# Score matmuls and PV matmuls of the attention loop: from one group after the other to one by one in turn

## The chip, the cores and the metric

The kernel runs on the 8 NeuronCores of one Trainium2 chip. Each core computes one element of the batch (8 sequences) with the same program and the same weights, and nothing passes between the cores. The metric is the device time of the slowest core, in microseconds (us).

## What is computed

Four layers, each with two token mixers side by side. What matters here is the attention branch:

```python
def dilated_pattern(q, k, v, slopes, window, dilation):
    ...
    s = jnp.einsum('bhrnqd,bhrnkd->bhrnqk', qb, kw) * (Dh ** -0.5)
    s = s - slopes[None, :, None, None, None, None] * (dist * dilation).astype(jnp.float32)
    s = jnp.where(valid[None, None, None], s, NEG_INF)
    m = jnp.max(s, axis=-1)
    p = jnp.exp(s - m[..., None])
    l = jnp.sum(p, axis=-1)
    o = jnp.einsum('bhrnqk,bhrnkd->bhrnqd', p, vw) / l[..., None]
...
def reference(x, g_norm, w_in, w_s, b_s, g_v, w_proj_a, w_proj_b, w_out, g_final):
    for layer in range(DEPTH):
        h = rmsnorm(x, g_norm[layer])
        proj = h @ w_in[layer]
        a_u, a_v, a_gate, q, k, v, b_gate, gate_logits = jnp.split(proj, splits, axis=-1)
        y_a = chunked_spatial_gating(...) * jax.nn.silu(a_gate)
        y_b = dilated_attention(q, k, v) * jax.nn.silu(b_gate)
        g_a, g_b = jnp.split(jax.nn.sigmoid(gate_logits), N_BRANCHES, axis=-1)
        merged = g_a * (y_a @ w_proj_a[layer]) + g_b * (y_b @ w_proj_b[layer])
        x = x + merged @ w_out[layer]
    return rmsnorm(x, g_final)
```

A sequence has 2048 positions, 16 heads of 64 channels, and three patterns of (window, dilation): (128, 1), (512, 4), (2048, 16). The three share one sum of numerators and denominators.

## The kernel before

The program is recorded first and emitted after: every operation is given to `P.op` (or a DMA to `P.dma`) with the buffers it reads and writes. The recorder appends it to the list of its engine and works out which semaphores it must wait for. The order in which the calls are made is the order on each engine; nothing reorders them later. All matmuls but the transposes are recorded on one line, L241; activations on L246, element-wise operations on L252, copies out of PSUM on L255.

A layer begins with the norm, then the V projection, whose result goes to DRAM (`vd`, 192 columns per pair of heads: 64 of V, 64 ones, 64 of V, so that a PV matmul yields numerators and denominators at once). Then come attention, the gate of branch B, a merge, the spatial gating of branch A (eight groups; in each a bias matmul of 1 row and 512 columns precedes four matmuls of 128x128), a second merge and the output projection.

Attention walks over eight head pairs, called heads 0 to 7 here (`hp`), and in each over four blocks of 512 queries (`b`). A block has ten score tasks: for each of the two heads of the pair (`hh`) two of dilation 1, two of dilation 4 and one of dilation 16.

- A score task has 4 matmuls of 128 columns (fewer in block 0), or for dilation 16 (`s3_fn`) 16 matmuls of 32 columns. Their weights are 64 rows of K (one head's channels, partitions 0 to 63 or 64 to 127) by 128 columns. They write one of the PSUM banks 4 to 7 (`ps4` to `ps7`, the task's number modulo 4). ScalarE takes the exponential of the bank, VectorE multiplies it by the mask.
- The task's PV part (`pv_fn`) has 4 matmuls of 128 columns, or 16 of 32. Their weights are 128 rows (keys) by 128 columns (V and ones), and they add into banks 0 to 3 (`ps0` to `ps3`). Dilations 4 and 16 write the bank with a stride of 4 or 16 columns.
- After a block's last task `norm_fn` divides numerators by denominators: three ScalarE operations and two VectorE operations.
- The Q and K projections of the next head are spread in between as tasks without a PV part (`qk_item`): 8 matmuls of 128 rows and 512 columns, after every fifth task, two per block. Head 7 has none.

A step of the loop (L541 to L554) issues the scores of task t and then the PV of task t-3. The first score of a step waits for ScalarE (the bank must be read out), the first PV for VectorE (the mask):

```python
tk["s"](tk)            # step t: scores, exponential, mask of task t
...
tk = tasks[t - SKEW]
tk["pv"](tk)           # then the PV of task t - 3
for f in tk["after"]:
    f()                # then division, loads of V
```

The V tiles of the next head are loaded by SP (`load_v0` early in a head, `load_v12` after the PV of its last task; L404, L409, L412); weights are loaded by POOL into four slots (L289).

Of the kernel before, what the change touches and what calls it, by code (L numbers as in the profile page):

```python
# [22 lines left out]
class Prog:  # L23
    ENG = ("pe", "act", "dve", "pool", "sp")

    def __init__(self, nc):
        self.nc = nc
        self.ins = {e: [] for e in self.ENG}
        self.lw = {}
        self.rd = {}  # L30
        self.groups = {}
        self.known = {e: {} for e in self.ENG}

    def _collect(self, eng, reads, writes):
        deps = {}

        def add(t):
            src, val = t
            if deps.get(src, -1) < val:
                deps[src] = val  # L40

        for k in reads:
            t = self.lw.get(k)
            if t is not None:
                add(t)
        for k in writes:
            t = self.lw.get(k)
            if t is not None:
                add(t)
            r = self.rd.get(k)  # L50
            if r:
                for src, val in r.items():
                    add((src, val))
        waits = []
        kn = self.known[eng]
        for src, val in deps.items():
            if src == ("e", "pe") and eng == "pe":
                continue
            if kn.get(src, -1) >= val:
                continue  # L60
            kn[src] = val
            waits.append((src, val))
            if src[0] == "e":
                self.ins[src[1]][val]["signal"] = True
        return waits
# [9 lines left out]
                r[src] = val  # L75

    def op(self, eng, fn, reads=(), writes=()):
        waits = self._collect(eng, reads, writes)
        idx = len(self.ins[eng])
        self.ins[eng].append(dict(fn=fn, waits=waits, signal=False, dma=None))  # L80
        self._update((("e", eng), idx), reads, writes)

    def dma(self, queue, group, fn, reads=(), writes=()):
        gk = ("dg", group)
        waits = self._collect(queue, tuple(reads), tuple(writes) + (gk,))
        cnt = self.groups.get(group, 0) + 16
        self.groups[group] = cnt
        self.ins[queue].append(dict(fn=fn, waits=waits, signal=False, dma=group))
        self._update((("d", group), cnt), tuple(reads), tuple(writes) + (gk,))
# [85 lines left out]
def build(l0, l1, final):  # L175
# [18 lines left out]
    P = Prog(nc)  # L194
# [56 lines left out]
    def tt(out, in0, in1, op, reads, writes, eng="dve"):  # L251
        P.op(eng, lambda e: e.tensor_tensor(out=out, in0=in0, in1=in1, op=op), reads, writes)  # L252
# [56 lines left out]
    for i in range(16):  # L309
        xs = XS[i % 8]  # L310
        P.dma("sp", "xs%d" % (i % 8), lambda e, xs=xs, i=i: e.dma_start(out=xs.ap, in_=x_d[i * 128:(i + 1) * 128, :]),  # L311
              writes=xs.k())
        for half in range(2):
            bank = (i * 2 + half) % 2
            for c4 in range(4):
# [3 lines left out]
                    reads=xs.k(ct * 128, (ct + 1) * 128) + IDT.k(), writes=psk(bank))  # L319
# [37 lines left out]
    for l in range(l0, l1):  # L357
# [3 lines left out]
              writes=WST.k())  # L361
# [15 lines left out]
        for i in range(16):  # L377
# [10 lines left out]
            for hb in range(2):  # L388
# [8 lines left out]
                reads=vst.k(), writes=tuple(("vd", hp_, i) for hp_ in range(8)))  # L397
# [142 lines left out]

        SKEW = 3  # L541
        for t in range(len(tasks) + SKEW):
            if t < len(tasks):
                tk = tasks[t]
                tk["sb"] = 4 + t % 4
                tk["pt"] = PT[t % 5]
                for f in tk["before"]:
                    f()
                tk["s"](tk)
            if t >= SKEW:  # L550
                tk = tasks[t - SKEW]
                tk["pv"](tk)
                for f in tk["after"]:
                    f()  # L554

        ti = [0]
        for j in range(4):
# [180 lines left out]
    for i in range(16):  # L738
        os_ = OS[i % 8]
        for half in range(2):  # L740
# [8 lines left out]
            else:  # L749
                act(os_.ap[:, 512:1024], PS[bank][:, :], AF.Copy, psk(bank), os_.k(512, 1024))  # L750
        P.dma("sp", "os%d" % (i % 8), lambda e, os_=os_, i=i: e.dma_start(out=out_d[i * 128:(i + 1) * 128, :], in_=os_.ap),
              reads=os_.k(), writes=(("out", i),))
# [23 lines left out]
def _prog(l0, l1, final):  # L776
    key = (l0, l1, final)
    if key not in _PROGS:
        _PROGS[key] = build(l0, l1, final)
    return _PROGS[key]  # L780
# [29 lines left out]
```

How the kernel before makes its waits and increments, by code:

```python
            def run(e, eng):  # L111
                for ins in self.ins[e]:
                    for src, val in ins["waits"]:
                        v = cnts[src[1]][val] if src[0] == "e" else val
                        eng.wait_ge(sems[src], v)
                    r = ins["fn"](eng)
                    if ins["dma"] is not None:
                        r.then_inc(sems[("d", ins["dma"])], 16)
                    elif ins["signal"]:
                        r.then_inc(sems[("e", e)], 1)
                if e == "sp":
                    for g in final_waits:
                        eng.wait_ge(sems[("d", g)], self.groups[g])
```

## Time and profile before

| | |
|---|---|
| median of 2 runs | 4726.24 us (4719.53 and 4732.95) |
| the profiled execution | 4733.41 us |
| span of its slowest core (core 5) | 4731.8 us |
| spans of the eight cores | 4680.9 to 4731.8 us |
| mean granted TensorE clock of core 5 | 0.895 |
| TensorE busy with matmuls | 4335.5 us, 92% |
| VectorE, ScalarE busy | 1820.8 us, 38%; 1742.0 us, 37% |

The span runs from the first to the last instruction of the slowest core. PE is TensorE, PEld its weight loads, which are a row of their own, since a load can run beside a matmul; DVE is VectorE, ACT is ScalarE. The granted clock (PEclk) is a share of 2.4 GHz: 1.0 or 0.5 at any moment, between them as a mean over a stretch. The timeline joins instructions of one engine into a row as long as they follow each other without idle time of 0.15 us or more; a new row shows that idle time in brackets.

### The profile page before, as it was taken

What the parts mean: (1) busy time and instruction counts of PE and PEld (TensorE: products, weight loads), DVE (VectorE), ACT (ScalarE), POOL (GpSimd) and SP (SyncE); (2) the same over time, 40 slices, a digit from 0 to 9 for tenths busy, and PEclk for the clock granted to TensorE, in tenths of its full rate; (3) what the DMA queues carried; (4) which work ended last, traced back from release to release, by engine and by line L of the source; (5) the groups of instructions that cost most, each with busy time, mean ns of one, the idle gap of its engine ahead of it and who ended that gap; (6) DMA issues with size and microseconds to landing.
All of it is one profiled execution on the core that took longest, in us unless ns stands there. A gap on an engine that the chain in (4) does not pass through costs nothing.

```text
span 4731.8 us, 83658 instructions; the slowest of 8 cores (4680.9 to 4731.8 us)
## 1 busy us (share of the span) xinstructions
PE 4335.5 (92%) x31168; PEld 2514.0 (53%) x31168; DVE 1820.8 (38%) x3273; ACT 1742.0 (37%) x3085; POOL 170.4 (4%) x200
## 2 busy tenths in 40 slices
PE   5988899999888999999979999999988999999997
PEld 3655554644455655464455555555436555646443
DVE  3344432353434443244334444224443444322434
ACT  3344442421234444142124545323222545524212
POOL 0000000000000000000000000000000000000000
PEclk7888879999898887999988887899998888799998
DMA  4412212223142112222323221122223221122222
GB/s 121 87 45 47 50 28 39 38 37 41 51 91 50 29 42 37 33 40 41 39 71 64 50 50 44 21 34 41 41 36 99 50 50 43 31 36 36 30 34 80
DMA packets 417621, 227.95 MB, mean 48 GB/s; under 512 B 203344, under 2 KB 404432, under 8 KB 417232
## 3 DMA queue, kind: packets, MB, share of 16 engines
q0 software_dynamic: 199808, 100.68, 16.7%
q1 hardware_dynamic: 217424, 121.93, 8.8%
q8 instruction: 262, 4.29, 0.4%
q14 instruction: 127, 1.04, 0.1%
HBM read 289.71 MB, written 33.55 MB: 68 GB/s over the span
## 4 chain that ended last, share of the span: by engine, by line
PE 83%; DMA 8%; ACT 4%; issue 2%; DVE 2%; SPq 1%; ACTq 0%; DVEq 0%; POOL 0%; POOLq 0%
PE ps L241 82%; DMA arena<-vd 5%; ACT arena L246 4%; DMA arena<-w_in 2%; DMA arena<-x 1%; DVE arena L252 1%; DVE arena L366 0%; SPq L409 0%; DVE arena L337 0%; PE ps L744 0%; PE ps L372 0%; SPq L311 0%; ACT L246 0%; ACTq L115 0%; DVE arena L733 0%
## 5 line engine op out<-in xcount | busy, mean ns | idle before, releaser
L241 PE MATMUL ps<-arena 128*128 128x512 bf16 (+5 forms) x30880 | 4289.0, 302 | 323.3 <-DMA arena<-vd 131.5
L241 PEld LDWEIGHTS ps<-arena 128*128 128x128 bf16 (+1 forms) x30880 | 2474.7, 112 | 2136.1 <-issue 854.8
L246 ACT ACTIVATE arena<-ps 128x512 bf16<-128x512 f32 (+2 forms) x2400 | 1386.0, 595 | 2601.3 <-PE ps L241 2290.4
L252 DVE TENSOR_TENSOR arena<-arena 128x512 bf16<-128x512 bf16 (+1 forms) x1600 | 709.9, 456 | 1059.0 <-ACT arena L246 1032.0
L252 DVE TENSOR_TENSOR arena<-ps,arena 128x512 bf16<-128x512 f32 (+3 forms) x800 | 534.9, 674 | 1140.5 <-PE ps L241 906.8
L255 DVE CAST arena<-ps 128x512 bf16<-128x512 f32 x320 | 221.4, 692 | 475.9 <-PE ps L241 472.9
L246 ACT ACTIVATE arena<-arena 128x512 bf16<-128x512 f32 (+4 forms) x528 | 261.0, 527 | 301.6 <-PE ps L241 196.2
L289 POOL DMA_DIRECT2D arena<-w_in x144 | 126.3, 879 | 3274.9 <-PE ps L241 3257.8
L680 DVE SCALAR_TENSOR_TENSOR arena<-arena,ps 128x512 bf16<-128x512 bf16 x128 | 88.1, 688 | 87.5 <-ACT arena L246 86.9
L366 DVE SCALAR_TENSOR_TENSOR arena<-arena 128x512 bf16<-128x512 f32 x128 | 86.2, 745 | 28.6 <-ACT arena L246 28.6
L683 DVE SCALAR_TENSOR_TENSOR arena<-arena 128x512 bf16<-128x512 bf16 x128 | 88.6, 692 | 13.7 <-DVE arena L680 0.5
L248 ACT ACTIVATE arena<-arena 128x1024 bf16<-128x1024 f32 x64 | 67.7, 1057 | 6.1
L246 ACT ACT_TABLE_LOAD x29 | 37.2, 1283 | 71.9 <-PE ps L241 48.0
L317 PE MATMUL ps<-arena 128*128 128x128 f32 x128 | 21.6, 319 | 28.0 <-DMA arena<-x 25.5
L255 DVE COPY arena<-ps 128x512 f32<-128x512 f32 x32 | 22.0, 691 | 41.4 <-PE ps L317 37.2
L372 PE MATMUL ps<-arena 128*128 128x128 f32 x32 | 10.0, 428 | 29.2 <-DVE arena L252 29.2
L289 POOL DMA_DIRECT2D arena<-w_pb x16 | 14.0, 873 | 562.0 <-PE ps L241 562.0
L317 PEld LDWEIGHTS ps<-arena 128*128 128x128 f32 x128 | 16.8, 164 | 32.4 <-issue 32.2
L638 DVE TENSOR_SCALAR arena<-arena 128x1024 bf16<-128x1024 bf16 x64 | 28.6, 484 | 11.4 <-ACT arena L246 8.0
L289 POOL DMA_DIRECT2D arena<-w_pa x16 | 14.0, 873 | 401.0 <-PE ps L241 401.0
L337 DVE TENSOR_SCALAR arena<-ps 128x512 f32<-128x512 f32 x20 | 13.8, 692 | 34.6 <-PE ps L241 34.6
L733 DVE SCALAR_TENSOR_TENSOR arena<-arena 128x512 f32<-128x512 f32 x32 | 21.6, 745 | 7.5 <-ACT arena L246 7.5
(14 smaller groups left out, 74.3 us busy)
## 6 DMA issues: line engine op xcount, KB each, us to landing
arena<-w_in POOLq DMA_DIRECT2D x144, 512.0 KB, 6.4
arena<-vd SPq DMA_DIRECT2D x96, 768.0 KB, 8.1
vd<-arena SPq DMA_DIRECT2D x64, 384.0 KB, 2.3
arena<-x SPq DMA_DIRECT2D x16, 512.0 KB, 15.6
arena<-w_pb POOLq DMA_DIRECT2D x16, 512.0 KB, 5.7
arena<-w_pa POOLq DMA_DIRECT2D x16, 512.0 KB, 5.6
arena<-w_o POOLq DMA_DIRECT2D x16, 512.0 KB, 6.6
out<-arena SPq DMA_DIRECT2D x16, 512.0 KB, 5.3
```

Of the source, the lines that this page charges most:

```text
L241: P.op("pe", lambda e: e.matmul(out, lhsT=lhsT, rhs=rhs, start=start, stop=stop, skip_group_check=True), reads, writes)
L246: P.op("act", lambda e: e.activation(out=out, in_=in_, func=func, scale=scale), reads, writes)
L248: P.op("act", lambda e: e.activation(out=out, in_=in_, func=func, scale=scale, accum_out=accum_out), reads, writes)
L252: P.op(eng, lambda e: e.tensor_tensor(out=out, in0=in0, in1=in1, op=op), reads, writes)
L255: P.op(eng, lambda e: e.tensor_copy(out=out, in_=in_), reads, writes)
L289: P.dma("pool", "w%d" % (i % NSLOT), lambda e: e.dma_start(out=slot.ap, in_=src), reads=(), writes=slot.k())
L317: P.op("pe", lambda e, bank=bank, c4=c4, xs=xs, ct=ct: e.transpose(PS[bank][:, c4 * 128:(c4 + 1) * 128], xs.ap[:, ct * 128:(ct + 1) * 128] ...
L366: P.op("dve", lambda e, ct=ct, s=s, rs=rs, l=l: e.scalar_tensor_tensor(out=HT.ap[:, ct, s * 512:(s + 1) * 512], in0=XT.ap[:, ct, s * 512:( ...
L638: P.op("dve", lambda e, c=c: e.tensor_scalar(out=VN[:, :, c, :], in0=VN[:, :, c, :], scalar1=SSQ.ap[:, c:c + 1], scalar2=None, op0=ALU.mul ...
L680: P.op("dve", lambda e, sgt=sgt, s=s: e.scalar_tensor_tensor(out=sgt.ap, in0=sgt.ap, scalar=1.0, in1=PS[gbk[s]][:, :], op0=ALU.add, op1=AL ...
L683: P.op("dve", lambda e, sgt=sgt, uus=uus: e.scalar_tensor_tensor(out=uus, in0=uus, scalar=0.5, in1=sgt.ap, op0=ALU.mult, op1=ALU.mult), uu ...
L733: P.op("dve", lambda e, ct=ct, s=s, rs=rs: e.scalar_tensor_tensor(out=XT.ap[:, ct, s * 512:(s + 1) * 512], in0=XT.ap[:, ct, s * 512:(s + 1 ...
```

## The change

The recorder gets a second mode: while `P.defer` holds a list, operations are appended to that list instead of to an engine. A step collects the score task's operations (`dA`) and the PV part's (`dB`), then records the score task's matmuls and the PV matmuls in turn, in proportion to their numbers and the score task first. After them come the score task's other operations (exponential, mask, or the copy of a projection), then the hooks (`norm_fn`, loads of V), as before.

```diff
+        self.defer = None
+
+    def replay(self, ent):
+        if ent[0] == "op":
+            self.op(*ent[1:])
+        else:
+            self.dma(*ent[1:])
...
     def op(self, eng, fn, reads=(), writes=()):
+        if self.defer is not None:
+            self.defer.append(("op", eng, fn, tuple(reads), tuple(writes)))
+            return
...
         for t in range(len(tasks) + SKEW):
+            dA, dB, hooks = [], [], []
...
+                P.defer = dA
                 tk["s"](tk)
+                P.defer = None
             if t >= SKEW:
                 tk = tasks[t - SKEW]
+                P.defer = dB
                 tk["pv"](tk)
-                for f in tk["after"]:
-                    f()
+                P.defer = None
+                hooks = tk["after"]
+            a_pe = [e_ for e_ in dA if e_[0] == "op" and e_[1] == "pe"]
+            a_rest = [e_ for e_ in dA if not (e_[0] == "op" and e_[1] == "pe")]
+            na, nb, ia, ib = len(a_pe), len(dB), 0, 0
+            while ia < na or ib < nb:
+                if ib >= nb or (ia < na and ia * nb <= ib * na):
+                    P.replay(a_pe[ia])
+                    ia += 1
+                else:
+                    P.replay(dB[ib])
+                    ib += 1
+            for e_ in a_rest:
+                P.replay(e_)
+            for f in hooks:
+                f()
```

The built order of TensorE shows it. Here are two steps without a projection, in the first head of layer 0; `ps4` and `ps5` take scores, `ps2` and `ps3` PV, and the brackets name the engine whose semaphore an instruction waits for. Before:

```order
L241 MATMUL ps4<-arena 128x128 [waits s_act]
L241 MATMUL ps4<-arena 128x128 x3
L241 MATMUL ps2<-arena 128x128 [waits s_dve]
L241 MATMUL ps2<-arena 128x128 x3
L241 MATMUL ps5<-arena 128x128 [waits s_act]
L241 MATMUL ps5<-arena 128x128 x3
L241 MATMUL ps3<-arena 128x128 [waits s_dve]
L241 MATMUL ps3<-arena 128x128 x3
```

and the same place now:

```order
L254 MATMUL ps4<-arena 128x128 [waits s_act]
L254 MATMUL ps2<-arena 128x128 [waits s_dve]
L254 MATMUL ps4<-arena 128x128
L254 MATMUL ps2<-arena 128x128
L254 MATMUL ps4<-arena 128x128
L254 MATMUL ps2<-arena 128x128
L254 MATMUL ps4<-arena 128x128
L254 MATMUL ps2<-arena 128x128
L254 MATMUL ps5<-arena 128x128 [waits s_act]
L254 MATMUL ps3<-arena 128x128 [waits s_dve]
L254 MATMUL ps5<-arena 128x128
L254 MATMUL ps3<-arena 128x128
```

The matmuls and their waits are the same; groups of four have become single matmuls in turn.

A little later on TensorE, past the end of the block: a score step and a projection step (`ps5`, 512 columns) with the PV of the next block, whose mask VectorE computes after the division. Before:

```order
L241 MATMUL ps4<-arena 128x128 [waits s_act]
L241 MATMUL ps4<-arena 128x128 x3
L241 MATMUL ps1<-arena 128x128 [waits s_dve]
L241 MATMUL ps1<-arena 128x128 x3
L241 MATMUL ps5<-arena 128x512 [waits s_act]
L241 MATMUL ps5<-arena 128x512 x7
L241 MATMUL ps0<-arena 128x128 [waits s_dve]
L241 MATMUL ps0<-arena 128x128 x3
```

and the projection step now:

```order
L254 MATMUL ps5<-arena 128x512 [waits s_act]
L254 MATMUL ps0<-arena 128x128 [waits s_dve]
L254 MATMUL ps5<-arena 128x512 x2
L254 MATMUL ps0<-arena 128x128
L254 MATMUL ps5<-arena 128x512 x2
L254 MATMUL ps0<-arena 128x128
L254 MATMUL ps5<-arena 128x512 x2
L254 MATMUL ps0<-arena 128x128
L254 MATMUL ps5<-arena 128x512
```

The PV that waits for VectorE stood behind all eight projection matmuls and stands behind the first of them now. The sequences of ScalarE, VectorE, POOL and SP are the same in both programs.

## Rows read from the trace of the kernel before

**Rows 1.** The page's head: span, busy time of each engine.
```profile
span 4731.8 us, 83658 instructions; the slowest of 8 cores (4680.9 to 4731.8 us)
...
PE 4335.5 (92%) x31168; PEld 2514.0 (53%) x31168; DVE 1820.8 (38%) x3273; ACT 1742.0 (37%) x3085; POOL 170.4 (4%) x200
```
**Rows 2.** Windows: the four attention stretches, and a projection stretch (TensorE alone).
```profile
core 5: us, PE busy (x) PEld busy (x) DVE busy (x) ACT busy (x) POOL busy (x), PEclk, DMA share, GB/s
175.04:682.70 507.66, 449.98 (x4386) 293.85 (x4386) 212.61 (x439) 246.93 (x457) 7.00 (x8) 0.83 0.21 43
1338.42:1841.90 503.48, 458.99 (x4387) 298.08 (x4387) 212.79 (x439) 246.91 (x456) 6.99 (x8) 0.81 0.20 44
2497.01:2988.68 491.67, 453.61 (x4386) 295.69 (x4386) 212.79 (x439) 246.87 (x456) 7.00 (x8) 0.83 0.20 44
3643.68:4134.44 490.76, 452.10 (x4386) 295.36 (x4386) 212.80 (x439) 247.00 (x457) 7.00 (x8) 0.83 0.19 43
...
700.00:840.00 140.00, 140.00 (x650) 1.00 0.29 38
```
**Rows 3.** Waits of the whole run: who waited for whom, total, times, longest.
```profile
PE ps L241 <- DMA arena<-vd: 131.5, 28, 7.9
...
PE ps L241 <- ACT arena L246: 73.0, 77, 4.3
...
PE ps L241 <- DVE arena L252: 45.6, 102, 1.8
```
**Rows 4.** Timeline of weight loads, spatial gating of layer 0.
```profile
941.62 0.42 PEld L241 LDWEIGHTS ps<-arena 128*128 128x128 bf16 x5 [0.23 <-issue]
942.27 0.42 PEld L241 LDWEIGHTS ps<-arena 128*128 128x128 bf16 x5 [0.23 <-issue]
942.92 0.42 PEld L241 LDWEIGHTS ps<-arena 128*128 128x128 bf16 x5 [0.23 <-issue]
```
**Rows 5.** Timeline of weight loads, head 7 of layer 0.
```profile
641.84 0.34 PEld L241 LDWEIGHTS ps<-arena 64*128 64x128 bf16 x4 [0.20 <-issue]
642.37 0.35 PEld L241 LDWEIGHTS ps<-arena 128*128 128x128 bf16 x4 [0.20 <-issue]
...
644.02 0.35 PEld L241 LDWEIGHTS ps<-arena 64*128 64x128 bf16 x4 [0.20 <-issue]
...
648.87 0.35 PEld L241 LDWEIGHTS ps<-arena 64*128 64x128 bf16 x4 [0.41 <-issue]
```
**Rows 6.** Timeline of weight loads, head 2 of layer 0.
```profile
345.05 0.66 PEld L241 LDWEIGHTS ps<-arena 64*128 64x128 bf16 x8 [0.21 <-issue]
345.92 2.59 PEld L241 LDWEIGHTS ps<-arena 64*128 64x128 bf16 x35 [0.21 <-issue]
```
**Rows 7.** Windows: two blocks of head 2, layer 0; two of head 7, layer 1.
```profile
329.85:343.62 13.77, 13.48 (x145) 9.01 (x144) 6.83 (x14) 7.35 (x13) 0.00 (x0) 1.00 0.01 2
343.62:357.39 13.77, 13.46 (x146) 8.99 (x144) 6.83 (x14) 8.04 (x15) 0.87 (x1) 1.00 0.30 39
...
1796.87:1810.77 13.90, 13.90 (x125) 9.53 (x125) 5.45 (x12) 7.84 (x14) 0.00 (x0) 0.50 0.01 1
1810.77:1825.51 14.74, 14.74 (x129) 10.36 (x129) 5.59 (x13) 7.67 (x13) 0.00 (x0) 0.50 0.01 2
```
**Rows 8.** Windows: heads 1, 2 and 7 of layer 1.
```profile
1391.81:1456.88 65.07, 57.74 (x560) 37.16 (x557) 27.34 (x57) 31.10 (x59) 0.87 (x1) 0.84 0.21 46
1456.88:1518.34 61.46, 55.96 (x560) 36.19 (x557) 27.35 (x57) 31.10 (x59) 0.87 (x1) 0.89 0.22 49
...
1780.99:1839.03 58.04, 51.73 (x474) 35.98 (x472) 21.83 (x48) 29.66 (x51) 0.87 (x1) 0.54 0.18 38
```
**Rows 9.** Timeline: TensorE behind a projection at a block's end.
```profile
321.63 0.59 PE L241 MATMUL ps<-arena 128*128 128x128 bf16 x5 [0.58 <-DVE arena L252]
```
**Rows 10.** Timeline: a load of V tiles and the matmuls that waited for it.
```profile
298.73 2.28 SPq L412 DMA_DIRECT2D arena<-vd  x1
...
307.44 13.60 PE L241 MATMUL ps<-arena 128*128 128x32 bf16 x122 [4.42 <-DMA arena<-vd]
```

More of the change, by code:

```diff
@@ L83, in dma @@
     def dma(self, queue, group, fn, reads=(), writes=()):
+        if self.defer is not None:
+            self.defer.append(("dma", queue, group, fn, tuple(reads), tuple(writes)))
+            return
         gk = ("dg", group)
```

## The prediction, made before the changed kernel ran

> **What bounds the kernel now.** I read the page's head first. TensorE's matmul row covers 92% of the span and no other engine reaches 40% [rows 1], so what stretches TensorE's own stream stretches the kernel. Next the windows by stage. The four attention stretches, one per layer, take 507.66, 503.48, 491.67 and 490.76 us, 1993.6 us together, with TensorE busy for 91% of them; the granted clock is 0.81 to 0.83 there and 1.00 in the projection stretch that follows [rows 2]. The change touches nothing else. Then the waits: in the whole run TensorE waited 131.5 us for the V tiles, 73.0 us for ScalarE and 45.6 us for VectorE [rows 3]. Attention is therefore not held by other engines: its score and PV instructions follow each other with their semaphores already satisfied, and its time is the price of the instructions in their order. So the question is what one order costs against the other.
>
> The timeline of weight loads answers it. In the gating stage four matmuls of 128 rows and 128 columns alternate with one bias matmul of 1 row and 512 columns. A new row of the timeline begins every 0.65 us, always at the return to 128 rows, with 0.23 us of idle ahead of it [rows 4]. These five matmuls stream 1024 columns. In the projection stretch 650 matmuls of 512 columns take 140.00 us, 0.215 us each [rows 2], so 1024 columns need 0.43 us. The remaining 0.22 us belong to two changes between a low and a full row count: 0.11 us each. In the last head of layer 0, at a granted clock of 0.5, the score matmuls (64 rows) and the PV matmuls (128 rows) come in fours, and every four begins a new row with 0.20 us or more of idle: from 641.84 to 644.02 four groups take 2.18 us, 0.545 each [rows 5]. Their 512 columns are 0.427 us at 1.2 GHz, so a change costs 0.12 us there too. At full clock the idle before the score group shows in the same way [rows 6]. Whenever TensorE goes from 64-row to 128-row weights or back, the next weights are not loaded ahead, and about 0.11 us (full clock) or 0.12 us (half) are lost.
>
> **The change part by part.** Nothing is added or removed: every engine but TensorE keeps its sequence, and TensorE has the same 31,168 matmuls. What moves is the order inside a step. Today a step issues 4 score matmuls, then 4 PV matmuls: two changes of row count. Afterwards it issues score, PV, score, PV and so on: eight. Where one of the two has 16 matmuls and the other 4, there are eight as well, since the one with more is cut into four parts. A projection (128 rows) against PV changes nothing. Over the program, as counted in the built order, the changes go from 2,088 to 7,400: 5,312 more. With 4 layers of 8 heads of 4 blocks there are 128 blocks, so 41.5 more in each.
>
> *Price of a block now.* Two blocks of head 2 in layer 0 ran wholly at full clock: 13.77 us each. Two of head 7 in layer 1, which has no projections, ran wholly at half: 13.90 and 14.74 us, mean 14.3 [rows 7]. A block's 16 projection matmuls cost 3.4 us at full clock and 16 x 512/1.2 = 6.8 us at half, so a block with projections is 13.8 us at full clock and 21.1 us at half.
>
> *Price of a block afterwards.* 41.5 x 0.11 = 4.6 us at full clock: 18.4 us. 41.5 x 0.12 = 5.0 us at half: 26.1 us, and 19.3 us in head 7. Unknown is whether one isolated matmul pays the same as the last of four. The bias matmul, alone among others, pays in full in both directions [rows 4]; strided PV groups at half clock show 0.41 us of idle instead of 0.20 [rows 5], which might shrink for one alone or return for each. I take the 0.11 and 0.12, with 0.08 and 0.16 as ends.
>
> *The clock.* In layer 1 heads 1 and 2 had 0.84 and 0.89, and head 7, scores and PV without projections, 0.54 [rows 8]. Taking off the V waits and head 7 (16 x 14.3 = 229 us), the other 112 blocks average (1993.6 - 131.5 - 229)/112 = 14.6 us, a tenth of the way from 13.8 to 21.1. Afterwards the stretches of scores and PV between two projections grow from 10.3 to 14.9 us per block while the projections stay at 3.4, so the heads come nearer to what head 7 is now. Neither end is shown: the mix could stay (19.2 us a block) or all could run at half (26.1). I take the middle of 18.4 and 26.1, 22.25 us.
>
> *Waits.* At the end of a block the division (three ScalarE and two VectorE operations) delays the masks of the following tasks. Today TensorE meets that delay after a step's eight projection matmuls and still waits 0.58 us for VectorE [rows 9]. Afterwards the waiting PV is the second instruction of that step, with seven projections (7 x 0.215 = 1.5 us) queued behind it. Against this, the two score steps before grow by 6 x 0.11 = 0.66 us each. Net +0.2 us a block at full clock, nothing at half: with half of the blocks, +11 us. Ends: 0, and 1.5 us x 112 = 168 us. The mask's ordinary latency stays hidden: it has two whole steps. The V tiles: TensorE waited 4.42 us at 307.44 for a load issued at 298.73 [rows 10], 28 such waits [rows 3]. Two growing steps lie between issue and need, so each shrinks by about 1.3 us: 131.5 - 36 = 95 us. Ends: no gain, and all gone.
>
> *Sum.* 112 x 22.25 = 2492, + 16 x 19.3 = 309, + 11, + 95 = 2907 us of attention against 1993.6: +913 us. The profiled execution took 4733.4 us (span 4731.8), 7 us over the median of the two runs shown, 4726.2. So 4733 + 913 = 5646, and about 5640 on the median's scale.
>
> **The rivals.** *A, the clock mix stays.* 112 x 19.2 + 309 + 11 + 95 = 2565, +571: about 5300 us. For it: outside the V waits TensorE never stands still for microseconds, only for tenths. Against: in head 7 that is just as true, and the clock lay at half.
>
> *B, all of attention at half.* 112 x 26.1 + 309 + 95 = 3327, +1333: about 6060 us. For it: head 7. Against: the projections themselves, eight long matmuls in a row of steps, stay, and in the projection stage the clock is 1.00 [rows 2].
>
> *C, not slower.* In the attention order of before, every change of row count coincides with a semaphore wait, since a step's first score waits for ScalarE and its first PV for VectorE. If the lost 0.11 us belong to the waiting instruction and not to the row count, the 5,312 new changes cost nothing, as the waits stay at 4,904. Then scores would fill the gaps of the strided PV writes: of the 0.87 us of one such step [rows 6], 0.43 us is streaming and 0.22 us the two changes, which leaves some 0.2 us to fill; over three such steps a block, 128 x 0.6 = 77 us at most, and with the half of it 4690 us. It decides below 95/5312 = 18 ns per change. Against: in the gating rows the return to 128 rows has no wait in the program and is just as late. That the weights are not loaded ahead at a change of row count is what the idle in rows 4 and 5 shows. The Trainium skill, "TensorE: Matmul & The Clock Gate", in "What happens when you issue a matmul", says that TensorE pulls weight loads ahead of running matmuls into a background buffer; by it alone the interleaved order would lose nothing, and C would hold. The trace disagrees at these places. "TensorEngine Tiling (Array Packing)" of the same skill, under "Key Properties", says that a change of tiling mode drains TensorE, which agrees with the 0.23 us of idle; no price is given there.
>
> **How the numbers follow.** The forecast, near 5640 us, has 0.63; A, near 5300, 0.18; B, near 6060, 0.15; C, near 4690, 0.04. Within the forecast, 0.08 to 0.16 us per change is -190 to +240 us, and the clock a fifth of the way to either side is +-170 us. The range of 5380 to 5930 takes in most of that and leaves out the ends of A and B and all of C. A measurement of this kernel tells about 2% from no change, 95 us. Faster by more than that: 0.01, from C's end. Within 2%: 0.03, the rest of C. Slower: 0.96, all the others.
>
> **What would show it.** In the changed profile the attention stretches should take about 720 us each, the rest of the span nothing more. The weight loads of scores and PV should no longer join into fours: idle before nearly each, though the timeline shows only those long enough. The granted clock in heads 0 to 6 should be 0.6 to 0.75 instead of 0.8 to 0.9. The wait of TensorE for the V tiles should fall below 131.5 us, that for VectorE should rise. The prediction is wrong if two scores and PV pairs pass in the time of four matmuls of one kind, if the clock rises, or if the time comes out of another stage.

## The result and the profile after

The changed kernel is slower: a median of 5663.92 us, where the kernel before, timed beside it, has 4753.18 us; the ratio is 1.188, with a 95% interval of 1.183 to 1.193. Executions in which the cores of one die ran at a lower clock are in the medians and left out of the ratios; where a kernel below had none or only one free of that, spans of cores of the other die are given.

The head of the page of the changed kernel, and the slice row of the granted clock:

```profile
span 5642.7 us, 83626 instructions; the slowest of 8 cores (5590.4 to 5642.7 us)
...
PE 5322.2 (94%) x31168; PEld 2815.2 (50%) x31168; DVE 1822.3 (32%) x3273; ACT 1771.7 (31%) x3085; POOL 170.3 (3%) x200
...
PEclk8766667999876666899986666699998666669998
```

The number of matmuls is that of [rows 1], and VectorE has the same busy time. TensorE's busy time rose by 987 us, the span by 910.9 us. The clock row shows four troughs of 6, one for each layer's attention. Now the windows of the changed kernel: four attention stretches, and a projection stretch. The columns are those of [rows 2].

```profile
core 7: us, PE busy (x) PEld busy (x) DVE busy (x) ACT busy (x) POOL busy (x), PEclk, DMA share, GB/s
172.27:915.01 742.74, 703.13 (x4388) 372.11 (x4388) 213.01 (x439) 254.92 (x457) 7.00 (x8) 0.64 0.15 30
1575.26:2295.57 720.31, 700.98 (x4386) 370.27 (x4386) 213.09 (x439) 254.43 (x456) 7.00 (x8) 0.64 0.14 31
2950.98:3668.51 717.53, 695.92 (x4386) 369.36 (x4386) 213.09 (x439) 254.11 (x456) 6.99 (x8) 0.65 0.14 30
4324.51:5043.23 718.72, 697.75 (x4386) 369.73 (x4386) 213.28 (x439) 254.64 (x456) 6.99 (x8) 0.65 0.14 30
930.00:1070.00 140.00, 140.00 (x650) 63.50 (x649) 30.02 (x53) 33.04 (x55) 8.60 (x10) 1.00 0.31 38
```

Attention takes 2899.3 us instead of 1993.6: 905.7 of the span's 910.9 us. The projection stretch has its 650 matmuls in 140.00 us at clock 1.00 as in [rows 2]. The granted clock of attention fell from 0.81-0.83 to 0.64-0.65. Between the two levels that is a share of (1 - PEclk) x 2 at the lower one: 34 to 38% of the time before, 70 to 72% after.

Two blocks of head 2 and two of head 7, and heads 1, 2 and 7, all of layer 1 (answering to [rows 7] and [rows 8]):

```profile
1799.86:1824.10 24.24, 24.19 (x146) 12.49 (x145) 6.83 (x14) 7.56 (x13) 0.00 (x0) 0.64 0.00 1
1824.10:1848.13 24.03, 23.94 (x147) 12.43 (x145) 6.83 (x14) 9.51 (x19) 0.87 (x1) 0.64 0.17 23
...
2230.86:2250.35 19.49, 19.49 (x126) 10.50 (x125) 5.54 (x12) 7.67 (x14) 0.00 (x0) 0.50 0.00 1
2250.35:2271.76 21.41, 21.41 (x129) 11.28 (x129) 5.63 (x12) 7.78 (x14) 0.00 (x0) 0.50 0.00 1
...
1663.86:1756.00 92.14, 90.22 (x559) 47.01 (x557) 27.34 (x56) 32.15 (x58) 0.87 (x1) 0.65 0.14 32
1756.00:1848.13 92.13, 90.45 (x559) 47.00 (x557) 27.33 (x56) 32.15 (x58) 0.87 (x1) 0.65 0.15 32
2213.35:2292.60 79.25, 74.94 (x476) 40.57 (x475) 22.52 (x48) 30.16 (x51) 0.87 (x1) 0.52 0.13 28
```

Head 7 is the place to read the price of the order alone, because its clock hardly moved: 0.54 before, 0.52 now. It went from 58.04 to 79.25 us. The built order has 202 more changes of row count in each head 7, so 21.21 / 202 = 0.105 us each. TensorE's busy time in it grew by more, 74.94 - 51.73 = 23.21 us or 0.115 us each, while its idle time shrank by 2.00 us. So the busy row holds the price of the changes as well as the streaming of columns. In heads 1 and 2 the clock moved as well (0.84 and 0.89 to 0.65), and they lose 27.1 and 30.7 us.

The weight loads of a score task and a PV part, dilation 4, head 7 of layer 1:

```profile
2246.47 0.33 PEld L254 LDWEIGHTS ps<-arena 64*128 64x128 bf16 x2 [0.22 <-issue]
2247.02 0.33 PEld L254 LDWEIGHTS ps<-arena 64*128 64x128 bf16 x2 [0.22 <-issue]
...
2248.68 0.33 PEld L254 LDWEIGHTS ps<-arena 64*128 64x128 bf16 x2 [0.22 <-issue]
```

In [rows 5] fours stood here; now a row holds one pair, score and PV, and 0.22 us of idle stands ahead of every pair. A pair takes 0.55 us; its 256 columns would be 0.213 us at 1.2 GHz. The rest, 0.34 us, is not the two changes alone, since the PV of dilation 4 writes its bank with a stride. In the kernel before, head 7 of layer 0, a score group and a strided PV group were:

```profile
647.34 0.35 PEld L241 LDWEIGHTS ps<-arena 64*128 64x128 bf16 x4 [0.20 <-issue]
647.90 0.56 PEld L241 LDWEIGHTS ps<-arena 128*128 128x128 bf16 x4 [0.21 <-issue]
```

The next group begins at 648.87, after 0.41 us of idle [rows 5]. So four pairs took 1.53 us (647.34 to 648.87) with two changes, and take 2.21 us now (2246.47 to 2248.68) with eight: 0.68 / 6 = 0.113 us for each change more. The strided write cost about 0.1 us per PV matmul there already, by 0.97 us for its group where a dense one has 0.55 [rows 5], and it still does. At full clock a step of this kind took 0.87 us before [rows 6]. In the changed kernel, where the clock was 1.00 for a moment, a window that holds four such pairs, with two matmuls cut by its edges:

```profile
333.38:334.88 1.50, 1.50 (x10) 0.76 (x9) 0.05 (x1) 0.60 (x1) 0.00 (x0) 1.00 0.00 0
```

That is 0.63 / 6 = 0.105 us per change, so the price is nearly the same at either level of the clock.

The waits of the changed kernel (who, for whom, total, times, longest):

```profile
PE ps L254 <- ACT arena L259: 73.6, 76, 4.3
...
PE ps L254 <- DMA arena<-vd: 47.0, 19, 7.6
PE ps L254 <- DVE arena L265: 44.4, 81, 1.4
```

Against [rows 3] the V tiles' wait fell by 84.5 us, the one for ScalarE stayed, and the one for VectorE stayed too, at 44.4 after 45.6.

### The profile page after: what moved, and what is told of

Its sections match the earlier page's. It is cut to its first block, busy times and chain, and to the rows that moved or that the text cites. A ratio compares the mean times of both kernels' runs of the same rounds, so it can differ in the third digit from the quotient of the medians.

```text
span 5642.7 us, 83626 instructions; the slowest of 8 cores (5590.4 to 5642.7 us)
## 1 busy us (share of the span) xinstructions
PE 5322.2 (94%) x31168; PEld 2815.2 (50%) x31168; DVE 1822.3 (32%) x3273; ACT 1771.7 (31%) x3085; POOL 170.3 (3%) x200
## 4 chain that ended last, share of the span: by engine, by line
PE 88%; DMA 6%; ACT 2%; issue 2%; DVE 1%; SPq 0%; ACTq 0%; POOL 0%; DVEq 0%; POOLq 0%
PE ps L254 88%; DMA arena<-vd 3%; ACT arena L259 2%; DMA arena<-w_in 2%; DMA arena<-x 1%; DVE arena L265 1%; DVE arena L379 0%; DVE arena L350 0%; SPq L422 0%; PE ps L775 0%; DMA out<-arena 0%; PE ps L385 0%; ACT L259 0%; DVE arena L268 0%; SPq L324 0%
## 5 line engine op out<-in xcount | busy, mean ns | idle before, releaser
L254 PE MATMUL ps<-arena 128*128 128x512 bf16 (+5 forms) x30880 | 5272.2, 316 | 249.1 <-ACT arena L259 73.6
L254 PEld LDWEIGHTS ps<-arena 128*128 128x128 bf16 (+1 forms) x30880 | 2773.3, 114 | 2746.4 <-issue 1110.8
L259 ACT ACTIVATE arena<-ps 128x512 bf16<-128x512 f32 (+2 forms) x2400 | 1413.1, 595 | 3476.9 <-PE ps L254 3387.0
L265 DVE TENSOR_TENSOR arena<-arena 128x512 bf16<-128x512 bf16 (+1 forms) x1600 | 711.4, 456 | 1504.5 <-ACT arena L259 1484.6
L265 DVE TENSOR_TENSOR arena<-ps,arena 128x512 bf16<-128x512 f32 (+3 forms) x800 | 535.0, 674 | 1139.4 <-PE ps L254 932.2
```

Source lines behind the costliest of these rows:

```text
L254: P.op("pe", lambda e: e.matmul(out, lhsT=lhsT, rhs=rhs, start=start, stop=stop, skip_group_check=True), reads, writes)
L259: P.op("act", lambda e: e.activation(out=out, in_=in_, func=func, scale=scale), reads, writes)
```

## The experiments

After the result two theories stood. R: each change of row count costs about 0.11 us, and the slower stream also takes the clock down. B, the rival: the loss belongs to the order itself, one accumulation bank after the other and a PV that stands early behind its semaphore, whatever the row counts. Later W was added: the early place of the waiting PV costs a share of its own.

**rows128_turn: the changed order, all matmuls of one row count.**

```diff
-mm(PS[sb][...], kt.ap[pb:pb + 64, kcur], qt.ap[pb:pb + 64, qsl],
+mm(PS[sb][...], kt.ap[:, kcur], qt.ap[:, qsl],
```

(the same for `kprev` and in `s3_fn`)

> The changed order, one score and one PV in turn, with score matmuls over all 128 rows (both heads' channels summed, so the scores are not the reference's). Theory R, the row count: an interleaved matmul is dear only because its row count differs from the one before. There is no such change left in attention, neither the 5312 new ones nor the 2088 old ones: 2088 x 0.11 = 230 us are saved against the kernel before, and the clock rises with it: 4400 to 4550 us. Theory B, the turns themselves: TensorE loses the time because successive matmuls go to different PSUM banks, or because the waiting PV stands second in its step and the exponential starts later. All of that is still there: 5500 to 5700 us.

Measured: 4777.4 us at its lowest, spans of 4737 to 4776 us on eight cores, clock 0.907. That is neither number. The 5,312 changes no longer cost what they did, but something else does. Its waits, then a row of its weight loads and a row of its matmuls in core 7:

```profile
PE ps L254 <- DVE arena L265: 337.6, 263, 2.6
...
PE ps L254 <- DMA arena<-vd: 73.3, 24, 6.0
```

```profile
1500.97 1.74 PEld L254 LDWEIGHTS ps<-arena 128*128 128x128 bf16 x28 [0.47 <-issue]
...
1505.19 9.18 PE L254 MATMUL ps<-arena 128*128 128x128 bf16 x78 [2.15 <-DVE arena L265]
```

28 loads of scores and PV in turn run in 1.74 us, 0.062 us each, without idle between them: with equal row counts the turn leaves no gap. A little later TensorE stands for 2.15 us, until VectorE (L265) releases it. The wait for VectorE is 337.6 us in all instead of 45.6.

**rows128_group: the same edit in the order of before.**

> The order of before, four scores and then four PV, with the same 128-row score matmuls (scores not the reference's). Theory R: no change of row count here either, so the same time as in turn, within 1%: 4400 to 4550 us. Theory B: the order of before has few turns, so it stays near the kernel before, 4650 to 4800 us, and some 900 us below the same kernel in turn.

Measured: 4494.59 us, ratio 0.948 (0.946 to 0.951), clock 0.94. R's number, though in part by luck: the 240 us won are what 2,088 changes cost at 0.115 us, but 100 us of new waits for VectorE and a gain by the clock (0.895 to 0.94) lie in them as well. Even the few changes of the kernel before cost it 5%; without them VectorE becomes late at block ends:

```profile
PE ps L241 <- DVE arena L252: 145.8, 142, 2.7
```

Full-height scores are no dearer than 64-row ones: in [rows 5] four loads with 64 rows and four with 128 last 0.34 to 0.35 us alike. So the row count of an instruction does not matter here, only its change. The order and its waits are those of the kernel before, so the price does not belong to the semaphore waits either, as rival C had it.

**twos: the changed kernel, but two scores, then two PVs, in turn** (3,680 changes instead of 7,400).

```diff
-                    P.replay(a_pe[ia])
-                    ia += 1
+                    for e_ in a_pe[ia:ia + 2]:
+                        P.replay(e_)
+                    ia += 2
```

(the same for `dB`)

> Two scores, two PV, two scores, two PV: 3680 changes of row count in the built order, 1592 more than before, where one by one has 5312 more. Theory R: the loss goes with the number of changes, (5664 - 4753) x 1592/5312 = 273 us, so about 5030 us (4950 to 5100; less if the clock keeps up). Theory W, the early wait: the waiting PV stands third instead of fifth in its step and the scores still end late, so most of the loss remains: 5400 us or more.

Measured: 5227.82 us at its lowest, ratio 1.104 (1.100 to 1.108), clock 0.838. Both expectations are missed. The 1,592 changes, 30% of the 5,312, should have left 0.11 x 1,592 = 175 us and some clock; it lost nearly 500. The wait for VectorE says where to look:

```profile
PE ps L254 <- DVE arena L265: 194.7, 178, 2.0
```

**head7_turn: the new order in head 7 alone** (808 more changes, at a clock that was already low).

```diff
-                if ib >= nb or (ia < na and ia * nb <= ib * na):
+                if ib >= nb or (ia < na and (t < 336 or ia * nb <= ib * na)):
```

> One by one only in the last head of each layer, where there are no projections and the clock is at half in both kernels; the other heads in the order of before. 808 more changes of row count than before. Theory R, a price per change that is paid at either clock: 808 x 0.12 = 97 us, read from the two traces 4 x (79 - 58) = 84 us: 4830 to 4860 us, the head at 79 us instead of 58. Theory K, the clock alone makes the loss and the changes are nearly free: the clock cannot fall further there, so below 4780 us.

Measured: ratio 1.0165 (1.014 to 1.019), 4811.44 us at its lowest. Head 7 of layer 1, in core 2:

```profile
core 2: us, PE busy (x) PEld busy (x) DVE busy (x) ACT busy (x) POOL busy (x), PEclk, DMA share, GB/s
...
1791.83:1872.50 80.67, 74.97 (x478) 40.67 (x476) 22.25 (x48) 31.15 (x55) 0.88 (x1) 0.53 0.13 27
```

Against 58.04 us in [rows 8], at a clock of 0.54 there and 0.53 here, 22.63 / 202 = 0.112 us per change, and 0.115 by TensorE's busy time (74.97 against 51.73 us): the price nearly by itself. Four such heads are 90 us; the whole kernel lost some 78 (0.0165 x 4735, the time of the kernel before in the executions that the ratios count; 66 to 90 by the interval), so 0.08 to 0.11 us per change, a little under R's range and above its rival's.

**rows128_turn_pg: rows128_turn, with the projections of a step ahead of its PV, as before the change.**

```diff
-                if ib >= nb or (ia < na and ia * nb <= ib * na):
+                if ib >= nb or (ia < na and (na == 8 or ia * nb <= ib * na)):
```

(8 matmuls has only a projection task)

> 128-row scores in turn with PV (scores not the reference's), but in a step with a projection the eight projection matmuls come first and the PV after, as in the kernel before. Theory RW: once the row count is the same, a turn costs nothing, and the 285 us between turn and group were the wait of a PV that stands second in a projection step (TensorE's wait for VectorE was 337.6 us in turn and 145.8 grouped). Then this is the grouped kernel again: 4470 to 4560 us, the wait for VectorE near 146 us. Theory B, that turns between score and PV banks cost something of themselves or that the exponentials start too late: near 4750 us.

Measured: 4520.3 us at its lowest, clock 0.942; in the profiled execution spans of 4493 to 4510 us on cores 0 to 3. That is within 26 us (0.6%) of rows128_group (4494.59), with every score and PV in turn: at most 26 / 5,312, about 5 ns, for each turn more. So the first half of B is refuted. Its second half holds for the projection steps: there the early place of the PV costs about 260 us (4777.4 against 4520.3). In core 3:

```profile
PE ps L254 <- DVE arena L265: 169.9, 247, 2.6
```

**twos_pg: twos, with the same rule for projections.**

> Two and two as in the run twos, but with projections grouped, 3680 changes of row count as there. Theory RW: the early wait goes (194.7 us for VectorE in twos against 45.6 before), so 5228 - 150 = about 5080 us; by changes alone 5030. Theory W' that the wait is only filled by another: 5180 us or more.

Measured: spans of 4923 to 4944 us on cores 4 to 7, clock 0.88; under both expectations. In core 5:

```profile
PE ps L254 <- DMA arena<-vd: 94.0, 27, 5.6
...
PE ps L254 <- DVE arena L265: 56.3, 133, 2.0
```

The wait for VectorE fell by 138 us, that for the V tiles rose by 43 (51.4 to 94.0), and the span fell by 290, with the clock up from 0.838 to 0.88. What is left over before, some 210 us in the profiled cores (4943.7 - 4731.8), is 0.13 us for each of the 1,592 extra changes, clock included. W holds, at a higher price than it was given.

**turn_pg: the changed kernel with the rule for projections and nothing else** (7,400 changes as before).

> The changed kernel, but with projection steps grouped: 7400 changes of row count as there, the waiting PV behind eight projections as in the kernel before. Theory RW: in the changed kernel the early wait is hidden by its slow steps (44.4 us for VectorE, 45.6 before), so nothing is to be had: 5580 to 5680 us. Theory W: the early wait is part of the loss: 5500 us or less.

Measured: 5562.54 us, ratio 1.176 (1.170 to 1.183), between the two expectations. In the full change the early place is worth some 57 to 72 us: 57 by the ratios (0.012 of 4735, where the two intervals touch, so the size is rough), 72 by the profiled spans (5642.7 and 5570.2 us). The view by operation and shape (busy, mean ns | idle before) of turn_pg, then of the kernel before:

```profile
L254 PE MATMUL ps<-arena 128*128 128x512 bf16 x10400 | 2723.6, 425 | 115.7 <-ACT arena L259 73.5 <-DMA arena<-w_in 40.4
L254 PE MATMUL ps<-arena 128*128 128x128 bf16 x4288 | 1103.2, 294 | 17.6 <-DVE arena L265 17.6
```

```profile
L241 PE MATMUL ps<-arena 128*128 128x512 bf16 x10400 | 2449.0, 394 | 120.4 <-ACT arena L246 73.0 <-DMA arena<-w_in 45.3
L241 PE MATMUL ps<-arena 128*128 128x128 bf16 x4288 | 615.8, 286 | 45.6 <-DVE arena L252 45.6
```

The matmuls of 512 columns are the same instructions in the same groups in these two kernels, and still took 275 us longer, 273 of it in the attention stretches: that is what the lower clock costs the projections that lie between scores and PV. And the wait for VectorE, 17.6 us here, is 44.4 in the changed kernel: longer steps hid the mask better, the early place gave it back.

**mirror: fewer changes.** Each step first issues the part that has the row count just used, which leaves 1,496 changes; PV goes ahead of projections.

```diff
+            parts = [a_pe, dB]
+            if rows == 128 or (a_pe and tk_rows == 128):
+                parts = [dB, a_pe]
```

> Groups as before, but each step issues first the part whose row count is the one just used (PV first after PV or a projection, scores first after scores): 1496 changes of row count instead of 2088. Theory R: 592 x 0.115 = 68 us less and a little by the clock, less what an earlier wait for the mask takes: 4620 to 4700 us. Theory N, that the changes of the order of before are hidden behind its waits for semaphores: no difference, 4735 us and above.

Measured: 4902.8 us at its lowest; in the profiled execution spans of 4875 to 4911 us on cores 4 to 7. The expectation is missed: it is slower than before with fewer changes. In core 5:

```profile
PE ps L254 <- DVE arena L265: 341.2, 141, 3.2
```

The PV stood ahead of the projections here too; the next run takes that away.

**mirror_pg: mirror, with projections first.**

```diff
-            if rows == 128 or (a_pe and tk_rows == 128):
+            if rows == 128 and not (a_pe and tk_rows == 128):
```

> As mirror, 1496 changes of row count, but a projection step issues its projection matmuls first and the PV after, as in the kernel before. Theory RW: mirror lost by the wait for VectorE alone (342.3 us against 45.6) and by the clock that fell with it; with that wait near 50 to 150 us the 592 saved changes show: 4620 to 4720 us. Theory N: the changes of the order of before cost nothing there, so 4735 us or more even with the wait gone.

Measured: 4631.65 us at its lowest, median 4659.29, ratio 0.982 (0.972 to 0.991), clock 0.917. The time is as expected, and theory N is refuted: some 85 us were won (0.018 x 4735; 40 to 130 by the interval), where 592 changes fewer are 65 us at 0.11. But the agreement in size says little, since the wait for VectorE is 144.8 us here, 99 more than before, and the clock rose from 0.895 to 0.917; the run does not part these three.

**padq: no changes, with the reference's scores.** VectorE copies the Q of a block into two buffers of 128 rows, zero in the other head's 64, one block ahead; scores then take 128 rows of K. It has 272 more VectorE operations (256 copies, 16 fillings with zeros), and the order of before on TensorE. The buffers lie in a place whose own load therefore comes after attention.

```diff
+                tcopy(QZ.ap[hh * 64:hh * 64 + 64, i_, :], src.ap[hh * 64:hh * 64 + 64, b_ * 512:(b_ + 1) * 512],
...
-mm(PS[sb][...], kt.ap[pb:pb + 64, kcur], qt.ap[pb:pb + 64, qsl],
+mm(PS[sb][...], kt.ap[:, kcur], qz[hh][:, ql],
```

> The order of before, with all computation kept: Q of a block is copied by VectorE into two buffers, one per head of the pair, whose other 64 rows are zero, and scores run over 128 rows. No change of row count is left in attention. Theory R: the time of the 128-row kernel in the order of before, 4492 us, plus what 256 copies of 64 x 512 cost where VectorE is waited for: 4490 to 4570 us, 0.95 to 0.965 of before. Theory Z, that the full-height scores were fast there for another reason (their data), or that the copies delay the masks: 4650 us or more.

Measured: 4502.05 us at its lowest, ratio 0.953 (0.946 to 0.959). As expected; what is left is again the mask at block ends:

```profile
PE ps L242 <- DVE arena L253: 140.1, 124, 2.7
```

**padq_skew4: padq with the PV four steps behind its scores** (`SKEW = 4`).

> The kernel with zero-padded Q (no change of row count), PV four steps after its scores instead of three. Without the changes the steps are short and TensorE waits 140.1 us for VectorE's masks at the blocks' ends. One step more of slack is about 0.6 to 0.9 us for each of 128 blocks: 60 to 110 us less, 4390 to 4450 us, ratio 0.93 to 0.94. If the masks are late by a fixed rate of VectorE instead, the wait stays: 4480 to 4520 us.

Measured: 4396.01 us at its lowest, ratio 0.931 (0.921 to 0.940), as expected: the fastest version, ahead of both kernels. The wait for VectorE and one attention stretch (core 5):

```profile
PE ps L242 <- DVE arena L253: 16.6, 43, 1.3
```

```profile
1250.75:1656.46 405.71, 369.20 (x4390) 303.98 (x4391) 226.54 (x501) 246.87 (x458) 7.00 (x8) 0.94 0.24 52
```

124 us of wait gone, 121 us of span (4515.2 to 4394.4). The stretch of a layer is 406 us, where the kernel before has 503 in the same layer [rows 2].

## Why the prediction was right, and where it was not

The total, 5640 us against 5663.92, was right, and for the main reason given. That it came so near is in part luck: the clock's term was a middle that no row supported, and two terms beside the main one were off in ways that cancelled.

*What bounds the kernel.* Right. Nothing outside attention moved, and no engine but TensorE.

*0.11 us per change of row count.* Right: 0.105 us in head 7 of the changed kernel and 0.112 in head7_turn (0.115 in both by the busy time), at half clock, where I had taken 0.12, and 0.105 at full clock. Isolated matmuls pay as the last of four does, and the strided PV writes add nothing to the price of a change. That it is not the turn is shown by the pair rows128_turn_pg and rows128_group, within 0.6% of each other in either order; that it is not the semaphore, by rows128_group against the kernel before. With that rival C falls. "TensorEngine Tiling (Array Packing)" of the Trainium skill, under "Key Properties", has a change of tiling mode drain TensorE. The runs agree in so far as a change costs 0.105 to 0.115 us; whether a drain is what takes it they do not show.

*The clock.* The direction was argued, the size was not: I took the middle between 18.4 and 26.1 us a block, since no row showed either end, and by luck it held: (2899.3 - 47.0 - 4 x 79.25) / 112 = 22.6 us, against 22.25. The granted clock was inside the 0.6 to 0.75 named. Rival A fails because the clock did not keep its mix, B because blocks with projections stayed at 0.64. What was shown is that the clock goes with the changes. With the projections first in their step, the mean of the whole run is 0.94 without changes (rows128_turn_pg), 0.917 with 1,496 (mirror_pg), 0.895 with 2,088 (the kernel before), 0.88 with 3,680 (twos_pg) and 0.80 with 7,400 (turn_pg). Yet TensorE was busy for 24.19 of a block's 24.24 us when its clock was 0.64. Why the lower level is granted to it no run tells.

*The V tiles.* Mis-sized: 84.5 us were saved, not 36. The step counted 1.3 us for two steps grown by their changes at full clock; with the clock down the two steps grow by their matmuls too, and a third of the waits vanish (28 to 19). That this is the reason was not tested by itself.

*The wait for VectorE.* This step failed in its sign: "that for VectorE should rise", and it went from 45.6 to 44.4 us. turn_pg takes it apart: the growth of the steps alone brings it to 17.6, the early place brings 26.8 back. I had set the two against each other, but at full clock only. And its cost was not the wait alone: some 57 to 72 us of time, against the 11 that I had allowed. My end of 168 us was nearer to what the same early place does where steps stay short (194.7 us of wait in twos, 337.6 in rows128_turn).

*The sum.* By its own terms: 112 blocks gave 2535 us instead of 2492 + 11, head 7 gave 317 (four times that of layer 1) instead of 309, the V wait 47 instead of 95: +32 + 8 - 48, so 2899 against 2907.

Split by cause, of the 906 us in attention: 5,312 x 0.11 = 584 for the changes themselves; some 57 to 72 for the early place (turn_pg); -84 for the V tiles. The other 335 to 350 are put down to the clock, 273 of them seen in the projections of turn_pg. The remaining 60 to 75, scores and PV at the lower clock, are only what is left over and were not measured by themselves; 0.005 us more or less per change would move them by 27 us.

The expectations for twos and mirror failed by the same step: I priced the early wait by the changed kernel, where long steps covered it. Where steps are short it comes out.

## What to carry to other kernels

Price an instruction order for TensorE first by how often the row count of the weights changes (here 0.11 us each time), then by the waits that it puts ahead of ready work on the same in-order engine, then by the granted clock, which fell with both here (0.94 without changes to 0.80 with 7,400; 0.94 to 0.907 by the early wait of rows128_turn). Where matmuls of 64 and of 128 rows must alternate, make their row counts equal with zeros instead of grouping them better: padq needed copies of Q (two per block) and no change in TensorE's order. A wait that a slow order hides is not gone; look for it again as soon as the order gets faster.

## What the runs showed of the hardware that was not expected

A score matmul over 128 rows costs no more than one over 64: four loads of either last 0.34 to 0.35 us [rows 5], and the kernel with padded Q is 4.7% faster than the one with 64-row scores. It is not the zeros that make it so, since rows128_group, without any, has nearly the same time (4494.59 and 4502.05 us). "TensorEngine Tiling (Array Packing)" of the Trainium skill advises row tiling for a contraction of 64, under "Performance Considerations"; in this kernel, where 64-row scores alternate with 128-row PV and do not run two at a time, the runs go the other way.

A wait of TensorE can cost more than its length. From twos to twos_pg the waits for VectorE and the V tiles together shrank by 96 us (194.7 + 51.4 to 56.3 + 94.0) and the span by 290, from rows128_turn to rows128_turn_pg by 117 us and 265, each time with a higher clock (0.838 to 0.88, 0.907 to 0.943). In both, the 10,400 matmuls of 512 columns alone took about 205 us less busy time (2759.5 to 2554.0, 2573.6 to 2369.2 us). From padq to padq_skew4, whose clock was 0.93 already, 100 us of such waits were worth 121 us.
